# One core, a hybrid decoder block: the block tables ahead of the second gate/up pass in VectorE's order, the numbers of three blocks in one bank, and a signal of its own for block 1

## The chip, the cores and the metric

One NeuronCore of a Trainium2 chip runs the whole program. The metric is device microseconds of one execution. Each profile is of one execution, with its own time given beside it; "the span" is from its first to its last instruction. TensorE, VectorE, ScalarE, GpSimd and SyncE appear in the rows as PE, DVE, ACT, POOL and SP.

## What is computed

A decoder block on 512 tokens of width 1024, all in float32: a mixer (gated DeltaNet heads beside causal pooling, one output projection) and behind it a mixture of 32 experts, of which each token takes 4. Cut to the part that the change touches:

```
logits = xt @ w_router + b_router              # 512 x 32
top_val, top_idx = lax.top_k(logits, 4)
gates = softmax(top_val)
for each expert e, for the tokens that chose it:
    gu   = xb @ w_gate_up[e] + b_gate_up[e]      # 1024 -> 2048
    gate = minimum(gu[:, :1024], 7); up = clip(gu[:, 1024:], -7, 7)
    act  = (up + 1) * gate * sigmoid(1.702 * gate)
    y    = (act @ w_down[e] + b_down[e]) * gate weight
out = x + sum over the 4 choices
```

Each expert has 8 MB of gate/up weights and 4 MB of down weights, 403 MB for all 32; they are read once each.

## The kernel before

**The mixture.** Tokens are handled in blocks of 32 slots, each block of one expert. A block's 1024 columns of work are spread over the four quarters of TensorE, 32 slots each. For a block, TensorE adds the bias (`gate_up_bias`), makes the gate/up products (`gate_up`, 8 units of weights, in two halves of the output columns, the second half four units behind the first), gathers the tokens of the next block but one with a 0/1 matrix `hot` (`gather`), reads that block's weights and row numbers out with the same matrix (`numbers`), and makes the down products (`down`, 4 units). VectorE makes the matrices (`make_hot`), the SwiGLU of each half (`swiglu_half`, five instructions, one sigmoid on ScalarE between them), the transposes and the block's row numbers (`slots_of`). GpSimd scatters the result rows to memory.

**The weights.** They come through a ring of 20 units of 1 MB, 12 units an expert. SyncE issues all of them, in one order written by hand: first the units of the first expert and some of the second, into places of the ring as the mixer's data leaves them, then, after three loads that wait for `tab_ok` (units 15, 18 and 19, the rest of the second expert's gate/up), the refills. A refill waits until TensorE has used the unit that lies in its place for the last time (`w_used`, at expert 0 also `side_ps`), and until the unit four ahead of it has landed.

**The first expert.** It gets at least three blocks. Blocks 0 and 1 are written out ahead of the loop: gate/up of block 0 into banks 0 and 3, of block 1 into banks 4 and 5 ("the second pass"), and their down products come later, together, in `down_late`, behind the loop that runs block 2. Their SwiGLU results lie in `actT_first`.

**The tables.** Which expert a block belongs to, in which order the experts are visited, and how many units have been used by then, is worked out on the chip in chains of small VectorE instructions, each waiting for the one before. First, from the counts of the experts: `key`, `kcol`, `pml` (lines 1307 to 1325). Then TensorE's `counts_spread` brings them into order (bank 6), a second chain (lines 1332 to 1352) follows, then TensorE's `tables_turned` (bank 6 again), and two VectorE instructions write the table (lines 1360 and 1361), which gives `tab_ok`. SyncE's loads, GpSimd's scatter, ScalarE's and TensorE's loops wait for it.

**Order on the engines.** Each engine runs its instructions in the order in which they are written. On TensorE, the work that goes between the units of the second pass is given by the dictionary `between`: key 4 is what comes after the first half of unit 4 and the second half of unit 0, and so on. Semaphores that the change touches: `actt_ok` (SwiGLU halves transposed; block g's bias waits for 2g of them), `act_side` (a step count between ScalarE, VectorE and GpSimd), `idx_ps` (sets of numbers made), `slot_ok` (sets of numbers read), `hot_ok` (matrices made), `tab_ps` (the two TensorE steps of the tables).

Of the kernel before, what the change touches and what calls it, by code (L numbers as in the profile page):

```python
# [32 lines left out]
SLOTS = 32  # L33
# [20 lines left out]
def moe_block(nc, x, attn_norm_w, w_in, conv_w, a_log, dt_bias, dn_norm_w, pool_w, pool_scale, w_out,  # L54
# [3 lines left out]
    with ctx:  # L58
# [165 lines left out]
        def gu_bank(half):  # L224

            return (0, 3)[half]
# [115 lines left out]
        def _(sp):  # L342
# [81 lines left out]
            sp.wait_ge(gi_ok, 1)  # L424
            sp.wait_ge(idx_ps, FIRST)
            for n in (15, *range(HOMES, RING)):
                load_unit(n // NU, n % NU, n)
# [40 lines left out]
        def _(pool):  # L468
# [127 lines left out]
            def scatter_late(i):  # L596

                link(G.tensor_tensor(rowi_first[i], rowj_first[i], qcol[:, :], ALU.add))
                pool.wait_ge(act_side, i + 2)
                G.indirect_dma_start(  # L600
                    out=pair_rows, out_offset=bass.IndirectOffsetOnAxis(ap=rowi_first[i], axis=0),
                    in_=ys_first[i], in_offset=None, bounds_check=T * TOPK * Q, oob_is_err=False).then_inc(late_out, 16)
# [254 lines left out]
        def _(dve):  # L857
# [3 lines left out]
            def step(ins, s, count):  # L861

                ins.then_inc(s, 1)
                dve.wait_ge(s, count)
# [392 lines left out]
            def slots_of_first(i):  # L1257

                dve.wait_ge(idx_ps, i + 1)
                step(V.tensor_reduce(wslot_first[i], ps[:, 7, 0:6].rearrange("p (n c) -> p c n", n=3), AX.X, ALU.add),  # L1260
                     info_step, i * 2 + 1)
                V.tensor_scalar(rowj_first[i], wslot_first[i][:, 1:2], OOB, float(Q), ALU.add,
                                ALU.mult).then_inc(info_step, 1)
                dve.wait_ge(info_step, i * 2 + 2)
                V.tensor_copy(sm[:, 38 + i:39 + i], wslot_first[i][:, 0:1]).then_inc(slot_ok, 1)

            def swiglu_half(g, half, done, b, to=actT):
# [14 lines left out]
                V.transpose(to[:, half], act_[:, half]).then_inc(actt_ok, 1)  # L1282
# [6 lines left out]
            step(V.tensor_tensor(hot_2, slots_at(2 * SLOTS), mine_first, ALU.is_equal), hot_ok, 3)  # L1289
# [36 lines left out]
            swiglu_half(0, 0, None, gu_bank(0), actT_first[0])  # L1326
            swiglu_half(0, 1, NU, gu_bank(1), actT_first[0])
            slots_of_first(0)
            rows_T(3)
            slots_of_first(1)  # L1330
# [21 lines left out]
            step(V.tensor_reduce(ebc[:, 0:1], key[:, 1, :], AX.X, ALU.add), ebc_ok, 2)  # L1352
            link(V.tensor_copy(tab[0:1, VISIT:VISIT + E], key[0:1, 0, :]))
# [4 lines left out]
            swiglu_half(1, 0, None, 4, actT_first[1])  # L1358
# [3 lines left out]
            swiglu_half(1, 1, 2 * NU, 5, actT_first[1])  # L1362
# [51 lines left out]
        def _(pe):  # L1414
# [435 lines left out]
            def numbers(free, hot=hot, gie=gie):  # L1850

                if free is not None:
                    pe.wait_ge(slot_ok, free)
                for b in range(TB):
                    last = mm(ps[:, 7, 0:6], hot[:, b].rearrange("p q s -> p (q s)"), gie[:, b], start=b == 0,
                              stop=b == TB - 1)
                last.then_inc(idx_ps, 1)
# [40 lines left out]
            def down_late():  # L1898

                pe.wait_ge(actt_ok, 4)  # L1900
# [36 lines left out]
            def expert_block(g, e):  # L1937
# [6 lines left out]

            gather(1, None, first_hot, landing=True)
# [7 lines left out]
                4: [counts_spread, lambda: (pe.wait_ge(gi_ok, 1), numbers(None, first_hot, gip[:, :, 0, :]))],  # L1953
                6: [lambda: gather(3, 2, hot_2)],
                9: [lambda: numbers(1, hot, gip[:, :, 0, :])]})
            numbers(2, hot_2, gip[:, :, 0, :])
            tables_turned()
# [36 lines left out]
```

## Time and profile before

| | |
|---|---|
| median of 3 runs | 1330.66 us (1330.34 to 1333.33) |
| the profiled execution's own time | 1332.22 us |
| its span | 1330.4 us |
| mean granted clock of TensorE | 0.979 |
| TensorE busy | 95% of the span |
| chain that ended last | DMA 50%, PE 45%, DVE 3% of the span |

The mixture takes the span from some 300 us on. The shares of the chain say which engine the end waited for at each moment, not who was busy; TensorE and the DMA engines are both busy nearly all of that time.

### The profile page before, as it was taken

The page shows a single profiled execution, that of the slowest core. Times are in us where ns is not written, and L with a number is a line of the kernel's source. Part 1 is how long each engine was busy: PE and PEld are TensorE (multiplying, and loading weights), DVE is VectorE, ACT ScalarE, POOL GpSimd, SP SyncE. Part 2 cuts the span into 40 slices and gives each one's busy share as a digit, 9 for nine tenths or more (in the row PEclk, how much of TensorE's full clock was granted, in tenths as well). Part 3 has the DMA queues.
Part 4 walks back from the last instruction along what each step waited for, and adds up shares of the span by engine and source line. Part 5 has one row for each costly group of instructions (what it writes and reads, how often), then busy time and mean ns, then how long its engine had stood idle before and what let it go on. Part 6 is the DMA issues. An engine that isn't in the chain of part 4 may idle for free.

```text
span 1330.4 us, 52680 instructions
## 1 busy us (share of the span) xinstructions
PE 1262.1 (95%) x21816; PEld 743.6 (56%) x21817; DVE 525.5 (39%) x1738; ACT 191.0 (14%) x439; POOL 160.7 (12%) x265
## 2 busy tenths in 40 slices
PE   7999999997999999999999999999999999988892
PEld 4446655444566656656655666656656655654451
DVE  6454223346233433433433433433433433422328
ACT  3431123332000000000000000000000000000002
POOL 4100420122110111011010111011011011001000
PEclk9999999999999999999999999999999999999886
DMA  6453131517999999999999999999999999999996
GB/s 221 143 189 128 33 141 55 203 49 286 405 397 417 414 411 417 412 416 413 418 412 418 405 417 416 417 410 418 413 412 417 410 416 411 417 417 418 418 420 252
DMA packets 96889, 455.73 MB, mean 343 GB/s; under 512 B 11058, under 2 KB 23019, under 8 KB 63499
## 3 DMA queue, kind: packets, MB, share of 16 engines
q1 hardware_dynamic: 92784, 445.69, 83.1%
q0 software_dynamic: 3888, 8.40, 1.7%
q8 instruction: 86, 1.41, 0.4%
q14 instruction: 25, 0.20, 0.0%
q10 hardware_dynamic: 106, 0.04, 0.0%
HBM read 432.53 MB, written 23.27 MB: 343 GB/s over the span
## 4 chain that ended last, share of the span: by engine, by line
DMA 50%; PE 45%; DVE 3%; issue 1%; SPq 0%; ACT 0%; DVEq 0%
DMA ring<-in_w_gate_up_dram 30%; DMA ring<-in_w_down_dram 20%; PE ps L1880 14%; PE ps L1456 11%; PE ps L1932 6%; PE ps L1476 4%; PE ps L1846 2%; PE ps L1517 2%; DVE ring L1401 1%; PE ps L1510 1%; PE ps L1872 1%; PE ps L1912 1%; DMA ring<-in_x_dram 0%; DVE ring L1409 0%; DVE ring L1404 0%
## 5 line engine op out<-in xcount | busy, mean ns | idle before, releaser
L1880 PE MATMUL ps<-ring,cat 128*32 128x256 f32 x9856 | 557.3, 384 | 8.0 <-DMA ring<-in_w_gate_up_dram 8.0
L1880 PEld LDWEIGHTS ps<-ring,cat 128*32 128x32 f32 x9856 | 307.1, 111 | 228.2 <-DMA ring<-in_w_gate_up_dram 10.9
L1932 PE MATMUL ps<-ring,cat 128*32 128x256 f32 x4800 | 278.3, 381 | 16.0 <-DMA ring<-in_w_down_dram 15.4
L1932 PEld LDWEIGHTS ps<-ring,cat 128*32 128x32 f32 x4800 | 142.3, 110 | 122.8 <-DMA ring<-in_w_down_dram 20.1
L1456 PE MATMUL ps<-hbuf,ring 128*128 128x512 f32 x320 | 147.7, 607 | 1.7 <-DVE hbuf L905 1.7
L1250 DVE TENSOR_REDUCE wslot<-ps 128x2 f32<-128x6 f32 x75 | 12.3, 164 | 324.6 <-ACT cat L834 323.1
L591 POOL DMA_INDIRECT pair_rows_dram<-cat,rowi x73 | 72.8, 997 | 456.5 <-ACT cat L834 456.5
L826 ACT ACTIVATE cat<-cat 128x128 f32<-128x128 f32 x154 | 47.7, 310 | 535.5 <-DVE cat L1274 535.5
L1846 PE MATMUL ps<-hbuf,cat 128*32 128x256 bf16 x2432 | 105.0, 273 | 0.0
L1274 DVE TENSOR_SCALAR cat<-ps 128x128 f32<-128x128 f32 x154 | 44.9, 291 | 138.5 <-PE ps L1880 138.4
L1456 PEld LDWEIGHTS ps<-hbuf,ring 128*128 128x128 f32 x320 | 58.8, 191 | 68.3 <-issue 65.9
L834 ACT ACTIVATE cat<-ps,wslot 128x256 f32<-128x256 f32 x75 | 35.6, 475 | 372.6 <-PE ps L1932 372.6
L1846 PE MATMUL ps<-aux,cat 128*32 128x256 bf16 x1216 | 87.2, 273 | 0.0
L1846 PEld LDWEIGHTS ps<-hbuf,cat 128*32 128x32 bf16 x2432 | 66.8, 97 | 15.7
L587 POOL TENSOR_TENSOR rowi<-rowj,qcol 128x1 int32<-128x1 int32 x75 | 15.4, 205 | 423.7 <-DMA pair_rows_dram<-cat,rowi 394.0
L1369 DVE COPY selu<-E 96x32 bf16 x75 | 13.3, 178 | 124.8 <-issue 124.8
L1476 PE MATMUL ps<-ring,cat 128*128 128x512 f32 x128 | 58.5, 600 | 2.3 <-DVE ring L1165 1.4
L1374 DVE TENSOR_TENSOR cat<-iotaf,rank 128x512 bf16 x75 | 51.9, 693 | 12.0 <-DVE gie L1370 12.0
L1282 DVE STREAM_TRANSPOSE cat<-cat 128x128 f32<-128x128 f32 x154 | 48.0, 312 | 5.2
L1278 DVE SCALAR_TENSOR_TENSOR cat<-cat 128x128 f32<-128x128 f32 x154 | 45.0, 292 | 5.3
L1281 DVE TENSOR_TENSOR cat<-cat 128x128 f32<-128x128 f32 x154 | 45.0, 292 | 5.2
L1275 DVE TENSOR_SCALAR cat<-ps 128x128 f32<-128x128 f32 x154 | 43.1, 280 | 0.0
(354 smaller groups left out, 809.8 us busy)
## 6 DMA issues: line engine op xcount, KB each, us to landing
ring<-in_w_gate_up_dram SPq DMA_DIRECT2D x256, 1024.0 KB, 10.0
ring<-in_w_down_dram SPq DMA_DIRECT2D x128, 1024.0 KB, 10.1
ring<-in_w_in_dram SPq DMA_DIRECT2D x10, 1024.0 KB, 6.3
pair_rows_dram<-cat SPq DMA_DIRECT2D x4, 2048.0 KB, 11.0
ring<-pair_rows_dram SPq DMA_DIRECT2D x4, 2048.0 KB, 18.5
ring<-in_w_out_dram SPq DMA_DIRECT2D x1, 4096.0 KB, 12.7
ring<-in_x_dram SPq DMA_DIRECT2D x4, 512.0 KB, 5.2
x_rows_dram<-ring SPq DMA_DIRECT2D x2, 1024.0 KB, 11.0
```

What stands on the lines that cost most here:

```text
L591: G.indirect_dma_start(out=into, out_offset=bass.IndirectOffsetOnAxis(ap=rowi[:, 0:1], axis=0), in_=ys, in_offset=None, bounds_check=limit ...
L826: A(sg[:, half], gc[:, half], ACT.Sigmoid, scale=ALPHA).then_inc(sg_ok, 1)
L1274: V.tensor_scalar(gc[:, half], ps[:, b, 0:P], LIMIT, None, ALU.min).then_inc(gc_ok, 1)
L1278: step(V.scalar_tensor_tensor(out=uc[:, half], in0=uc[:, half], scalar=1.0, in1=gc[:, half], op0=ALU.add, op1=ALU.mult), uc_step, n * 2 + 2)
L1281: step(V.tensor_tensor(act_[:, half], uc[:, half], sg[:, half], ALU.mult), act_ok, n + 1)
L1282: V.transpose(to[:, half], act_[:, half]).then_inc(actt_ok, 1)
L1374: step(V.tensor_tensor(hot[:, :, :, :], slots, mine, ALU.is_equal), hot_ok, count)
L1456: last = mm(bank(m % 2), win[:, piece % 3, k, m % 2 * P:(m % 2 + 1) * P], hT[:, k, :], start=k == 0, stop=k == KD - 1)
L1476: last = mm(bank(n % 2), catT[:, k, b * P:(b + 1) * P], wout[:, k, 512 * half:512 * (half + 1)], start=i == 0, stop=i == KD - 1)
L1846: last = mm(ps[SLOTS * q:SLOTS * (q + 1), 2, 0:QD].rearrange("p (j i) -> p j i", i=SLOTS), hot[:, b, 0, :], rows, start=b == 0 and n == 0, ...
L1880: last = mm(ps[SLOTS * q:SLOTS * (q + 1), banks[half], 0:2 * P].rearrange("p (s j i) -> p s j i", s=2, j=4), x[:, SLOTS * u:SLOTS * (u + 1 ...
L1932: last = mm(ps[SLOTS * q:SLOTS * (q + 1), 1, 0:QD], actT[:, c // 4, SLOTS * (c % 4):SLOTS * (c % 4 + 1)], w[:, i, q * QD:(q + 1) * QD], st ...
```

## The change

VectorE does the second chain of the tables before the SwiGLU of blocks 0 and 1 and no longer behind that of block 0; the matrix `hot_2` is made between the two chains; the numbers of blocks 0 and 1 are read out behind both blocks' first halves. TensorE's `counts_spread` comes after the first half of unit 0, all three sets of numbers come after unit 7 into different columns of bank 7 (columns 8, 16 and 0), without a wait for the set before, and `tables_turned` comes ahead of the pass's last two halves. Block 0's second half counts for three on `actt_ok`, and block 1's two halves are told on `act_side` instead, for which `down_late` and the late scatters now wait. SyncE issues units 18 and 19 ahead of 15, and only 15 waits for the three sets of numbers.

```diff
@@ sync
             sp.wait_ge(gi_ok, 1)
+            for n in range(HOMES, RING):
+                load_unit(n // NU, n % NU, n)
             sp.wait_ge(idx_ps, FIRST)
-            for n in (15, *range(HOMES, RING)):
+            for n in (15,):
                 load_unit(n // NU, n % NU, n)
@@ gpsimd, scatter_late
-                pool.wait_ge(act_side, i + 2)
+                pool.wait_ge(act_side, i + 4)
@@ vector, slots_of_first
-                dve.wait_ge(idx_ps, i + 1)
-                step(V.tensor_reduce(wslot_first[i], ps[:, 7, 0:6].rearrange("p (n c) -> p c n", n=3), AX.X, ALU.add),
+                dve.wait_ge(idx_ps, FIRST)
+                step(V.tensor_reduce(wslot_first[i], ps[:, 7, 8 * i + 8:8 * i + 14].rearrange("p (n c) -> p c n", n=3), AX.X, ALU.add),
...
-            def swiglu_half(g, half, done, b, to=actT):
+            def swiglu_half(g, half, done, b, to=actT, told=actt_ok, by=1):
...
-                V.transpose(to[:, half], act_[:, half]).then_inc(actt_ok, 1)
+                V.transpose(to[:, half], act_[:, half]).then_inc(told, by)
...
-            step(V.tensor_tensor(hot_2, slots_at(2 * SLOTS), mine_first, ALU.is_equal), hot_ok, 3)
...
-            swiglu_half(0, 0, None, gu_bank(0), actT_first[0])
-            swiglu_half(0, 1, NU, gu_bank(1), actT_first[0])
-            slots_of_first(0)
-            rows_T(3)
-            slots_of_first(1)
+            step(V.tensor_tensor(hot_2, slots_at(2 * SLOTS), mine_first, ALU.is_equal), hot_ok, 3)
             dve.wait_ge(tab_ps, 1)
...
             step(V.tensor_reduce(ebc[:, 0:1], key[:, 1, :], AX.X, ALU.add), ebc_ok, 2)
+            swiglu_half(0, 0, None, gu_bank(0), actT_first[0])
+            rows_T(3)
...
-            swiglu_half(1, 0, None, 4, actT_first[1])
             dve.wait_ge(tab_ps, 2)
             link(V.tensor_copy(tab[0:1, E + 1:USED], ps[0:1, 6, 0:2 * P]))
             step(V.tensor_scalar(tab[0:1, USED:VISIT], nbf[0:1, 2, :], float(NU), float(-NU), ALU.mult, ALU.add), tab_ok, 1)
-            swiglu_half(1, 1, 2 * NU, 5, actT_first[1])
+            swiglu_half(0, 1, NU, gu_bank(1), actT_first[0], by=3)
+            swiglu_half(1, 0, None, 4, actT_first[1], told=act_side)
+            for i in range(2):
+                slots_of_first(i)
+            swiglu_half(1, 1, 2 * NU, 5, actT_first[1], told=act_side)
@@ tensor
-            def numbers(free, hot=hot, gie=gie):
+            def numbers(free, hot=hot, gie=gie, at=0):
...
-                    last = mm(ps[:, 7, 0:6], hot[:, b].rearrange("p q s -> p (q s)"), gie[:, b], start=b == 0,
+                    last = mm(ps[:, 7, at:at + 6], hot[:, b].rearrange("p q s -> p (q s)"), gie[:, b], start=b == 0,
...
-                pe.wait_ge(actt_ok, 4)
+                pe.wait_ge(act_side, 3)
...
+            def numbers_first():
+
+                pe.wait_ge(gi_ok, 1)
+                for i, one in enumerate((first_hot, hot, hot_2)):
+                    numbers(None, one, gip[:, :, 0, :], (8, 16, 0)[i])
...
-                4: [counts_spread, lambda: (pe.wait_ge(gi_ok, 1), numbers(None, first_hot, gip[:, :, 0, :]))],
-                6: [lambda: gather(3, 2, hot_2)],
-                9: [lambda: numbers(1, hot, gip[:, :, 0, :])]})
-            numbers(2, hot_2, gip[:, :, 0, :])
-            tables_turned()
+                0: [counts_spread],
+                5: [lambda: gather(3, 2, hot_2)],
+                7: [numbers_first],
+                9: [tables_turned]})
```

The order in the program, at three places. A row is line, operation, what it writes and reads, shape and the semaphores it waits for; `x3` is three alike. A float32 matmul of these rows is two in the trace. Line numbers of the changed kernel are two higher here and there.

VectorE at the end of the first chain, before: behind the two copies into `pml` stands the first SwiGLU half of block 0.

```order
L1324 COPY ring<-ring 128x128 [waits dve_step]
L1325 COPY ring<-ring 128x128 [waits dve_step]
L1274 TENSOR_SCALAR cat<-ps 128x128 [waits gu_half,ebc_ok]
L1275 TENSOR_SCALAR cat<-ps 128x128
L1278 SCALAR_TENSOR_TENSOR cat<-cat 128x128 [waits gc_ok,uc_step]
L1281 TENSOR_TENSOR cat<-cat 128x128 [waits sg_ok,uc_step]
```

The same place now: `hot_2` (the 128x512 one) and at once the second chain, which waits for TensorE's `counts_spread`.

```order
L1325 COPY ring<-ring 128x128 [waits dve_step]
L1326 COPY ring<-ring 128x128 [waits dve_step]
L1327 TENSOR_TENSOR ring<-iotaf,rank 128x512 [waits ebc_ok]
L1329 COPY ring<-ps 128x32 [waits tab_ps,hot_ok]
L1330 COPY ring<-ps 128x32 [waits dve_step]
```

The second chain has moved ahead of both halves of block 0 and both sets of row numbers.

VectorE where the table is written (`tab`), before: one half of block 1 stands ahead of it, the other half behind it.

```order
L1274 TENSOR_SCALAR cat<-ps 128x128 [waits gu_half,dve_step]
L1275 TENSOR_SCALAR cat<-ps 128x128
L1278 SCALAR_TENSOR_TENSOR cat<-cat 128x128 [waits gc_ok,uc_step]
L1281 TENSOR_TENSOR cat<-cat 128x128 [waits sg_ok,uc_step]
L1282 STREAM_TRANSPOSE cat<-cat 128x128 [waits act_ok]
L1360 CAST tab<-ps 1x256 [waits tab_ps]
L1361 TENSOR_SCALAR tab<-ring 1x32 [waits dve_step]
L1274 TENSOR_SCALAR cat<-ps 128x128 [waits w_used,tab_ok]
L1275 TENSOR_SCALAR cat<-ps 128x128
```

The same place now: behind the table come the second half of block 0 and the first of block 1 (and then both `slots_of_first` and the second half of block 1).

```order
L1358 CAST tab<-ps 1x256 [waits tab_ps,dve_step]
L1359 TENSOR_SCALAR tab<-ring 1x32 [waits dve_step]
L1276 TENSOR_SCALAR cat<-ps 128x128 [waits w_used,tab_ok]
L1277 TENSOR_SCALAR cat<-ps 128x128
L1280 SCALAR_TENSOR_TENSOR cat<-cat 128x128 [waits gc_ok,uc_step]
L1283 TENSOR_TENSOR cat<-cat 128x128 [waits sg_ok,uc_step]
L1284 STREAM_TRANSPOSE cat<-cat 128x128 [waits act_ok]
L1276 TENSOR_SCALAR cat<-ps 128x128 [waits gu_half]
L1277 TENSOR_SCALAR cat<-ps 128x128
```

Three halves now stand behind the table, where one stood.

TensorE at the end of the second pass, before: the numbers (128x6) wait for the reading of the set before (`slot_ok`), and `tables_turned` (1x128) comes last.

```order
L1855 MATMUL ps<-gip,cat 128x6 [waits slot_ok]
L1855 MATMUL ps<-gip,cat 128x6 x3
L1880 MATMUL ps<-ring,cat 32x256 [waits slot_in6]
L1880 MATMUL ps<-ring,cat 32x256 x3
L1880 MATMUL ps<-ring,cat 32x256 [waits slot_in7]
L1880 MATMUL ps<-ring,cat 32x256 x3
L1855 MATMUL ps<-gip,ring 128x6 [waits slot_ok]
L1855 MATMUL ps<-gip,ring 128x6 x3
L1832 MATMUL ps<-ring 1x128 [waits ebc_ok]
L1832 MATMUL ps<-ring 1x128
```

The same place now.

```order
L1857 MATMUL ps<-gip,cat 128x6 x4
L1857 MATMUL ps<-gip,ring 128x6 x4
L1882 MATMUL ps<-ring,cat 32x256 [waits slot_in4]
L1882 MATMUL ps<-ring,cat 32x256 x3
L1882 MATMUL ps<-ring,cat 32x256 [waits slot_in5]
L1882 MATMUL ps<-ring,cat 32x256 x3
L1834 MATMUL ps<-ring 1x128 [waits ebc_ok]
L1834 MATMUL ps<-ring 1x128
L1882 MATMUL ps<-ring,cat 32x256 [waits slot_in6]
L1882 MATMUL ps<-ring,cat 32x256 x3
L1882 MATMUL ps<-ring,cat 32x256 [waits slot_in7]
L1882 MATMUL ps<-ring,cat 32x256 x3
```

`tables_turned` has two halves of gate/up behind it, and the waits for `slot_ok` are gone.

## Rows read from the trace of the kernel before

**Rows 1.** The page: GB/s that the DMA engines moved, in 40 equal slices.

```profile
GB/s 221 143 189 128 33 141 55 203 49 286 405 397 417 414 411 417 412 416 413 418 412 418 405 417 416 417 410 418 413 412 417 410 416 411 417 417 418 418 420 252
```

**Rows 2.** Busy time by stretch (columns in the first row), around the first loop block.

```profile
core 0: us, PE busy (x) PEld busy (x) DVE busy (x) ACT busy (x) POOL busy (x), PEclk, DMA share, GB/s
324.00:328.00 4.00, 1.67 (x32) 0.75 (x24) 2.90 (x17) 0.00 (x0) 0.00 (x0) 1.00 0.07 29
328.00:332.00 4.00, 0.95 (x4) 0.34 (x4) 3.53 (x17) 0.62 (x2) 0.00 (x0) 0.57 0.00 0
332.00:336.00 4.00, 3.10 (x36) 1.56 (x40) 1.42 (x7) 0.00 (x0) 0.19 (x1) 0.50 0.86 334
336.00:340.00 4.00, 4.00 (x56) 1.81 (x52) 0.99 (x3) 0.00 (x0) 0.00 (x0) 0.65 1.01 418
372.00:376.00 4.00, 4.00 (x83) 3.03 (x77) 2.37 (x8) 0.31 (x1) 0.18 (x1) 1.00 0.79 269
```

**Rows 3.** The chain that ended last: start us, us, what.

```profile
332.54 0.32 DVE cat L1282
...
332.90 0.61 PE ps L1872 x5
333.52 9.59 PE ps L1880 x121
343.10 1.31 PE ps L1846 x40
...
369.49 5.19 PE ps L1880 x96
...
374.84 11.50 DMA ring<-in_w_down_dram
...
1278.15 10.37 DMA ring<-in_w_down_dram
```

**Rows 4.** VectorE in order of time: start us, us, what [idle before, releaser].

```profile
311.56 0.45 DVE L1244 STREAM_TRANSPOSE cat<-ps 128x256 f32<-128x256 f32 x1 [0.22 <-PE ps L1846]
...
316.12 0.23 DVE L1325 COPY ring<-ring 128x128 f32<-128x128 f32 x1
...
324.51 0.16 DVE L1260 TENSOR_REDUCE sm<-ps 128x2 f32<-128x6 f32 x1 [1.46 <-PE ps L1855]
...
324.97 0.18 DVE L1332 COPY ring<-ps 128x32 f32<-128x32 f32 x1
...
330.75 0.37 DVE L1360 CAST tab<-ps 1x256 int32<-1x256 f32 x1
331.16 0.17 DVE L1361 TENSOR_SCALAR tab<-ring 1x32 int32<-1x32 f32 x1
...
334.38 0.16 DVE L1250 TENSOR_REDUCE wslot<-ps 128x2 f32<-128x6 f32 x1 [1.53 <-issue]
...
337.35 0.69 DVE L1374 TENSOR_TENSOR cat<-iotaf,rank 128x512 bf16 x1 [0.16 <-DVE gie L1370]
```

**Rows 5.** TensorE in order of time, from the second pass to the loop.

```profile
315.65 0.41 PE L1872 MATMUL ps<-cat,selu 96*32 96x256 bf16 x8
...
318.58 0.63 PE L1825 MATMUL ps<-ring 32*128 32x32 f32 x4
319.14 0.26 PE L1855 MATMUL ps<-gip,aux 128*128 128x6 bf16 x4
319.32 1.93 PE L1880 MATMUL ps<-ring,cat 128*32 128x256 f32 x32
...
328.47 0.95 PE L1832 MATMUL ps<-ring 128*1 128x128 f32 x4 [2.81 <-DVE ring L1352]
...
342.94 0.39 PE L1846 MATMUL ps<-hbuf,cat 128*32 128x256 bf16 x8
```

**Rows 6.** SyncE's queue: the first load behind `tab_ok`.

```profile
331.36 0.81 SPq L364 DMA_DIRECT2D ring<-in_w_gate_up_dram  x2
```

**Rows 7.** TensorE in order of time, two waits for weights near the end.

```profile
1185.27 4.48 PE L1880 MATMUL ps<-ring,cat 128*32 128x256 f32 x48 [1.77 <-DMA ring<-in_w_gate_up_dram]
...
1247.38 2.80 PE L1880 MATMUL ps<-ring,cat 128*32 128x256 f32 x48 [1.74 <-DMA ring<-in_w_gate_up_dram]
```

## The prediction

> **What bounds the kernel now.** I read the slices of the page first. From the eleventh slice on (a slice is 33.3 us) the transfers run at 400 to 420 GB/s until the last one [rows 1], so the mixture is a stream of weights that hardly pauses, and what matters is when it starts and where it pauses. The stretches show the one large pause: from 324 to 332 us the DMA share is 0.07 and then 0.00 [rows 2]. The loads that end it are the three behind `tab_ok`; the first leaves SyncE at 331.36 [rows 6], 0.03 us after the second table instruction ends (331.16 + 0.17) [rows 4]. In the same stretch TensorE waits 2.81 us for the second table chain [rows 5], is then idle until 332.90, and its clock is granted at 0.57, 0.50 and 0.65, which is a mixture of its two levels, 1.2 and 2.4 GHz [rows 2]. The chain that ended last goes through the same place: the last SwiGLU half of VectorE until 332.86, then TensorE's block 2, 0.61 us of bias and 9.59 us of gate/up at the low clock [rows 3]. TensorE carries the chain until 374.69 (369.49 + 5.19 and a step), where SyncE issues a refill, and from 374.84 it is almost all transfers, up to the last at 1278.15 [rows 3]. From 372 to 376 the transfers moved only 269 GB/s, because refills waited for TensorE's blocks [rows 2, 3]. So the end hangs on two starts: that of the stream (331.36) and that of block 2 on TensorE (332.90), and TensorE has the last word at 372.
>
> **The change, step by step.** I rebuild the stretch from 315.65, where the second pass begins [rows 5]. The unit of gate/up work is a matmul at 5.19 / 96 = 0.054 us [rows 3], eight to a half of a unit.
>
> *Start of the pass.* Before, bias and 48 matmuls lay between 315.65 and 318.58 [rows 5]; with 40 of them taken off (2.16 us), `counts_spread` may start at 316.42. Its input is ready when the copy of line 1325 ends, 316.12 + 0.23 = 316.35 [rows 4]: no wait. It takes 0.56 us (318.58 to 319.14) [rows 5], until 316.98. Meanwhile VectorE makes `hot_2`, 0.69 us as its twin of the same shape at 337.35 [rows 4], until 317.07, so it costs the second chain some 0.05 us. At its old place `hot_2` saved nothing that counts: VectorE waits for TensorE soon after, at 311.56 for 0.22 us [rows 4], and now waits there 0.9.
>
> *Second chain.* Before, from 324.97 [rows 4] until TensorE was released at 328.47 [rows 5], 3.50 us; now from 317.10 to 320.60. Behind it come one half, `rows_T` (0.45) [rows 4] and the five small table rows. Before, one half and those five lay between 328.47 and 330.75, 2.28 us; so VectorE stands ready at 320.60 + 2.28 + 0.45 = 323.33.
>
> *TensorE until `tables_turned`.* From 316.98: 56 matmuls, 3.03 us, to 320.01; the gather, 1.31 [rows 3], to 321.32; 32 matmuls, 1.73, to 323.05; three sets of numbers, 0.18 each (319.14 to 319.32) [rows 5], to 323.59; 16 matmuls, 0.87, to 324.46. For `tables_turned` the trace has 0.95 us [rows 5], most of it at the low clock; the nearest row at the full one is `counts_spread`, 0.63 [rows 5]. I take the middle, 0.80, and keep 0.63 and 0.95 as bounds. VectorE reads at 325.26, so it waits 1.9 us there: its own list isn't the limit, TensorE's is. The two table instructions take 0.58 us (330.75 to 331.33) [rows 4]: `tab_ok` at 325.84, and SyncE's first load at 325.87, **5.5 us earlier**. That units 18 and 19 go ahead of 15 costs nothing: the numbers are made at 323.59, before `tab_ok`, and the first user is block 3, behind all of block 2 and `down_late`.
>
> *Start of block 2.* A half takes 1.52 us (331.33 to 332.86) [rows 3, 4]. With block 0's second half `actt_ok` reaches 4 at 327.36, and TensorE's bias begins at 327.40 instead of 332.90: 5.5 us. TensorE has 16 matmuls behind `tables_turned`, to 326.1, so it idles 1.3 us instead of 2.81 and 3.48.
>
> *What is late next.* Block 2's gate/up ends at 327.40 + 0.41 [rows 5] + 128 x 0.054 = 334.73, at the full clock. The gather behind it needs `hot_ok` 4 from VectorE. There, two halves and two sets of row numbers (0.46 each, 324.51 to 324.97) [rows 4] are still ahead: 327.36 + 1.52 + 0.92 + 1.52 = 331.32, against 332.86. Then 1.53 us of register loads until line 1250, and 3.66 us from 334.38 to the end of the matrix (337.35 + 0.69) [rows 4]: 336.51, against 338.04. This is a **new wait** of 1.8 us on TensorE. The gather starts at 336.55 instead of 342.94 [rows 5]: **6.4 us earlier**. The 5.5 of the start and the 2.9 of the lost clock are more than this, and the wait takes the rest. Queued behind the gather are block 2's down products, `down_late` and block 3, all moved by the same 6.4; `down_late`'s new wait for `act_side` is met at 331.3, ten us ahead.
>
> *Which of the two starts counts at 372.* The stream gains 5.5, TensorE 6.4. In the stretch from 372 to 376 the stream stood still for (418 - 269) / 418 x 4 = 1.4 us for want of TensorE [rows 2], so it may fall behind by that much before it decides; it falls behind by 0.9 at most. TensorE decides, and the sum is 6.4. From there on all is the same work in the same order.
>
> *Elsewhere nothing:* GpSimd's late scatters wait for a count that is higher by just the two signals that were added, and SyncE's loads ahead of `tab_ok` are as they were.
>
> The profiled execution: span 1330.4 - 6.4 = 1324.0, and its own time, 1332.22, becomes 1325.8. It lies 1.6 us above the median of the runs, 1330.66, which becomes **1324.3**. The bounds of `tables_turned` move it by 0.2 us, an unfilled array at the gather by as much.
>
> **Rivals.**
>
> *A, the clock falls in the new wait.* Near the end TensorE waited 1.77 us for a weight, and the next 48 matmuls took 4.48 us; after a wait of 1.74 us the same 48 took 2.80 [rows 7]. So a wait of this length loses 1.68 us, or nothing. Ours is 1.8 us. It would take 1.68 from the 6.4: 4.7, and 1326.0. For it speaks that there are already two idle stretches within ten us, against it that the first, 1.3 us, is shorter than either row. [...]
>
> *B, the clock falls already ahead of block 2,* in the 1.3 us. Then the gate/up takes its old 0.61 + 9.59 us [rows 3] and ends at 337.60 instead of 343.10: 5.5, with VectorE's matrix ready by then; 1325.2.
>
> *C, the tables do not come much earlier,* because TensorE is held in the pass by what was put ahead of them (the gather needs `hot_2`, the numbers need GpSimd's `gi_ok`), and reaches `tables_turned` only at the pass's end. Then only the wait of 2.81 us [rows 5] is saved: 1327.9, not to be told from no change. By the sum above, `hot_2` is ready 2.9 us before the gather; C needs an error in my order of events.
>
> *D, slower.* One mechanism: the new wait at the gather puts TensorE into the low clock and keeps it there through block 2's down products, `down_late` and block 3. Each us at the low clock loses half a us of full work. Before, the low stretch was (0.43 + 0.50 + 0.35) x 2 x 4 = 10.2 us long [rows 2]; again as long, but wholly filled with work, it would take 5.1 of the 6.4 us. Slower than before it is from 12.8 us on, and by 4.0 us only from 20.8: 1334.7. Against it: the work behind the gather is dense, and the low stretch near the end was short (1.68 us lost) [rows 7].
>
> **Numbers.** Less than 0.3%, 4.0 us, can't be told from no change here: that is from 1326.7 to 1334.7. Chances: as worked out 0.50, A 0.27, B 0.08, C 0.11, D 0.04. The likeliest, with its bounds, lies between 1323.3 and 1325.2 (1325.2 if the stream's 5.5 decides after all, 1323.3 if the clock and the wait cost less than reckoned). Up to A and B it reaches 1326.0, and the runs before spread from 0.3 below to 2.7 above their median; with room for this and for C the range is 1322.6 to 1327.9. Faster: the likeliest, B and most of A, some of which the spread carries over 1326.7: 0.80. Same: C and the rest of A: 0.16. Slower: 0.04.
>
> **What would show it.** The DMA pause should shrink to some 2.5 us, with the first load near 325.9; `tables_turned` near 324.5 with no wait; block 2's bias near 327.4; a wait of TensorE for VectorE's matrix, near 2 us, ahead of the gather at 336.5; the full clock from 328 to 340; block 3's bias 6.4 us earlier than before, and the last transfer by as much. I am wrong if `tab_ok` comes after 327.5, if TensorE waits for the counts in the second pass by more than 0.3 us, if the low clock shows between 336 and 350, or if the last transfer gains less than block 3 did, which would say that the stream, not TensorE, decides.

## The result, and the profile after

| | before | after |
|---|---|---|
| median of 6 runs | 1331.1 us (1327.68 to 1333.33) | 1322.44 us (1321.93 to 1324.87) |
| the profiled execution's own time, its span | 1332.22, 1330.4 us | 1323.36, 1321.5 us |
| mean granted clock of TensorE | 0.979 | 0.984 |

The ratio, which is estimated from all the runs and is not the quotient of the two medians, is 0.9939, with a 95% interval from 0.9924 to 0.9954: 8.1 us faster, between 6.1 and 10.1. Forecast were 6.4 us and 1324.3. The direction and the mechanism up to the gather came out. The size was too small, and the median lies 0.16 us below the lower end of the range, 1322.6.

Times in the two profiles can't be set side by side as they stand, for the second pass of the changed kernel begins at 314.11 and not at 315.65. Those 1.54 us don't come from the change, which leaves TensorE's order ahead of that pass as it was. They come from the mixer, 300 us earlier: the same eight matmuls of the first projection, behind the same wait of 1.66 us, took 5.37 us in one execution and 3.67 in the other, and the granted clock from 14 to 18 us was 0.64 and 0.51 in the first and 1.00 in the second. TensorE in order of time, first of before, then of after:

```profile
13.54 5.37 PE L1456 MATMUL ps<-hbuf,ring 128*128 128x512 f32 x8 [1.66 <-DVE hbuf L905]
```

```profile
13.70 3.67 PE L1458 MATMUL ps<-hbuf,ring 128*128 128x512 f32 x8 [1.66 <-DVE hbuf L907]
```

Of the ten profiles of this study three (before, and the third and sixth experiment) start the second pass between 315.27 and 315.65, seven between 313.64 and 314.11. These three, and no others, show the low clock in the mixer, the third and the sixth at another place than before, near 122 us (last section). So below every place is counted from the start of the second pass of its own profile, and "earlier" means that.

TensorE after, in order of time (the rows that answer to [rows 5]):

```profile
314.11 0.41 PE L1874 MATMUL ps<-cat,selu 96*32 96x256 bf16 x8
...
314.88 0.63 PE L1827 MATMUL ps<-ring 32*128 32x32 f32 x4
...
321.63 0.25 PE L1857 MATMUL ps<-gip,aux 128*128 128x6 bf16 x4
321.75 0.24 PE L1857 MATMUL ps<-gip,cat 128*128 128x6 bf16 x4
321.85 0.24 PE L1857 MATMUL ps<-gip,ring 128*128 128x6 bf16 x4
...
322.91 0.49 PE L1834 MATMUL ps<-ring 128*1 128x128 f32 x3
...
325.88 0.40 PE L1874 MATMUL ps<-cat,selu 96*32 96x256 bf16 x8 [1.51 <-DVE cat L1284]
326.11 7.08 PE L1882 MATMUL ps<-ring,cat 128*32 128x256 f32 x128
334.73 0.40 PE L1848 MATMUL ps<-hbuf,cat 128*32 128x256 bf16 x8 [1.54 <-DVE cat L1376]
...
347.05 0.39 PE L1874 MATMUL ps<-cat,selu 96*32 96x256 bf16 x8
```

Block 2's gate/up before, for comparison:

```profile
333.31 9.80 PE L1880 MATMUL ps<-ring,cat 128*32 128x256 f32 x128
```

`counts_spread` (L1827) runs without a wait, and so does `tables_turned` (L1834), ahead of which 2.81 us were waited. Block 2's bias (325.88) comes 5.49 us earlier, after a wait of 1.51 us for the SwiGLU of block 0; its gate/up takes 7.08 us, not 9.80. The new wait is there, 1.54 us for VectorE's matrix (L1376), and the gather behind it comes 6.67 us earlier.

VectorE after (to [rows 4]):

```profile
315.61 0.19 DVE L1329 COPY ring<-ps 128x32 f32<-128x32 f32 x1 [0.29 <-PE ps L1827]
...
318.88 0.19 DVE L1349 TENSOR_REDUCE ring<-ring 128x1 f32<-128x32 f32 x1
...
323.61 0.41 DVE L1358 CAST tab<-ps 1x256 int32<-1x256 f32 x1 [1.96 <-PE ps L1834]
324.06 0.17 DVE L1359 TENSOR_SCALAR tab<-ring 1x32 int32<-1x32 f32 x1
...
333.99 0.69 DVE L1376 TENSOR_TENSOR cat<-iotaf,rank 128x512 bf16 x1 [0.16 <-DVE gie L1372]
```

The second chain runs from 315.61 to 319.07. VectorE then waits 1.96 us for `tables_turned`, and the table stands at 324.23. SyncE's queue sends the first load at once (to [rows 6]), and the first refills 5.3 us behind it:

```profile
324.26 1.28 SPq L364 DMA_DIRECT2D ring<-in_w_gate_up_dram  x3
329.52 4.04 SPq L364 DMA_DIRECT2D ring<-in_w_down_dram  x4
```

The stretches (columns as in [rows 2]):

```profile
324.00:328.00 4.00, 2.49 (x49) 1.32 (x48) 3.52 (x19) 0.62 (x2) 0.00 (x0) 1.00 0.64 223
328.00:332.00 4.00, 4.00 (x83) 2.23 (x76) 1.90 (x10) 0.31 (x1) 0.08 (x1) 1.00 1.01 422
332.00:336.00 4.00, 2.46 (x72) 1.61 (x64) 2.18 (x8) 0.31 (x1) 0.11 (x1) 1.00 1.00 403
336.00:340.00 4.00, 4.00 (x87) 2.28 (x80) 1.80 (x7) 0.31 (x1) 0.00 (x0) 1.00 1.03 413
...
364.00:368.00 4.00, 4.00 (x102) 3.33 (x95) 2.27 (x9) 0.62 (x2) 0.18 (x1) 1.00 0.96 377
372.00:376.00 4.00, 4.00 (x84) 2.37 (x80) 1.05 (x7) 0.47 (x1) 0.99 (x1) 1.00 1.03 415
```

The clock is granted at 1.00 in all of them, and the standstill at 372 (269 GB/s in [rows 2]) is gone but for a dip to 377 in one stretch.

A smaller standstill of before has gone too, which [rows 2] don't show: from 340 to 344, behind a block 2 at the low clock, 339 GB/s. Over the first 50 us of the stream, counted from the first load behind the table, the mean rose from 385 to 400 GB/s. That is 1.8 us of transfers at 415 GB/s (an estimate from these lines), of which the standstill at 372 is the greater part. Two stretches of before, then one of after:

```profile
340.00:344.00 4.00, 4.00 (x100) 2.49 (x96) 2.16 (x8) 0.62 (x2) 0.00 (x0) 1.00 0.91 339
331.36:381.36 50.00, 47.70 (x904) 29.05 (x908) 15.39 (x59) 4.07 (x11) 5.20 (x9) 0.93 0.96 385
```

```profile
324.26:374.26 50.00, 46.95 (x949) 29.35 (x952) 19.04 (x79) 5.16 (x14) 5.55 (x10) 1.00 0.99 400
```

The last load of weights, in the chain that ended last (to the last row of [rows 3]):

```profile
1269.53 10.23 DMA ring<-in_w_down_dram
```

It lands at 1279.76; before it was 1278.15 + 10.37 = 1288.52. That closes the account of the two spans, 8.9 us: 1.54 in the mixer; 5.56 because the first load leaves 10.15 us behind the start of the second pass and not 15.71; 1.66 because the stream, from the first of these loads to the last landing, takes 955.50 us and not 957.16; 0.1 in the tail behind it (41.9 before, 41.7 after). Without the mixer's share 7.4 us are left, within the interval of the ratio.

### The profile page after: what moved, and what is told of

It is laid out like the page before. It is cut to its first block, busy times and chain, and to the rows that moved or that the text cites. A ratio compares the mean times of both kernels' runs of the same rounds, so it can differ in the third digit from the quotient of the medians.

```text
span 1321.5 us, 52682 instructions
## 1 busy us (share of the span) xinstructions
PE 1257.5 (95%) x21816; PEld 742.0 (56%) x21817; DVE 521.3 (39%) x1738; ACT 190.9 (14%) x439; POOL 160.2 (12%) x265
## 3 DMA queue, kind: packets, MB, share of 16 engines
q8 instruction: 86, 1.41, 0.4%
## 4 chain that ended last, share of the span: by engine, by line
PE 59%; DMA 36%; DVE 3%; issue 1%; SPq 0%; DVEq 0%; ACT 0%
PE ps L1882 22%; DMA ring<-in_w_gate_up_dram 20%; DMA ring<-in_w_down_dram 16%; PE ps L1458 11%; PE ps L1934 9%; PE ps L1478 4%; PE ps L1848 4%; PE ps L1519 2%; DVE ring L1403 1%; PE ps L1874 1%; PE ps L1512 1%; DMA ring<-in_x_dram 1%; PE ps L1925 1%; PE ps L1914 1%; PE ps L1857 0%
## 5 line engine op out<-in xcount | busy, mean ns | idle before, releaser
L1376 DVE TENSOR_TENSOR cat<-iotaf,rank 128x512 bf16 x75 | 51.9, 693 | 12.0 <-DVE gie L1372 11.9
```

The lines of the kernel that those rows point to most:

```text
L1376: step(V.tensor_tensor(hot[:, :, :, :], slots, mine, ALU.is_equal), hot_ok, count)
```

## The experiments

The prediction had named its own weak point: if the last transfer gains less than TensorE's block 3 does, the stream decides and not TensorE. It gained more, 7.2 us against 6.98, which leaves the question open. So two theories were set against each other. **Theory E**, the prediction's verdict on this change: TensorE's blocks have the last word on the refills near 372, and the end follows block 3. **Theory S**: the stream decides; the end follows the first load behind the table and the standstills after it, and TensorE only has to be early enough not to cause one. All eight kernels, with the two of the change (places in us behind the start of the second pass, each from a single profile; "stream" is from the first load behind the table to the last landing; each experiment's ratio is to the runs of before that were made beside it, and that of the changed kernel to the 1331.1 us above):

| kernel | first load | block 3's bias | stream | last landing | median of runs, us | ratio to before (95%) |
|---|---|---|---|---|---|---|
| before | 15.71 | 39.92 | 957.16 | 972.87 | 1330.2 (29 and 17 runs) | |
| after | 10.15 | 32.94 | 955.50 | 965.65 | 1322.44 | 0.9939 (0.9924 to 0.9954) |
| 1 signal undone | 10.15 | 36.86 | 959.83 | 969.98 | 1327.49 | 0.9978 (0.9966 to 0.9990) |
| 2 signal alone | 15.70 | 36.31 | 955.17 | 970.87 | 1328.77 | 0.9987 (0.9977 to 0.9996) |
| 3 stream held | 15.44 | 32.94 | 955.26 | 970.70 | 1328.71 | 0.9988 (0.9978 to 0.9998) |
| 4 tables at 5 | 8.26 | 31.04 | 956.54 | 964.80 | 1321.02 | 0.9929 (0.9914 to 0.9945) |
| 5 unit 15 ahead | 6.34 | 31.54 | 958.21 | 964.55 | 1320.3 | 0.9924 (0.9912 to 0.9937) |
| 6 numbers alone | 15.32 | 38.90 | 957.26 | 972.58 | 1329.91 | 0.9993 (0.9983 to 1.0002) |
| 7 load order undone | 10.15 | 32.94 | 955.56 | 965.71 | 1323.83 | 0.9948 (0.9935 to 0.9960) |
| 8 half in the idle time | 10.08 | 31.44 | 956.80 | 966.88 | 1323.1 | 0.9945 (0.9932 to 0.9958) |

**3, the stream held.** TensorE and VectorE as in the changed kernel; SyncE's loads behind the table wait in addition until block 1's second half is done, some 5 us later.

```diff
             sp.wait_ge(gi_ok, 1)
+            sp.wait_ge(act_side, 3)
             for n in range(HOMES, RING):
```

> The changed kernel with SyncE held: the three loads behind tab_ok wait also for block 1's second half (act_side 3), so the stream starts 15.4 us after the start of the second pass, nearly as before (15.7; changed 10.2), while TensorE and VectorE keep the changed order and block 2's gather its 20.6. Theory E: the time of the changed kernel, at most 1 us more. Theory S: only 2 to 2.5 us below before, some 5 us slower than the changed kernel.

Measured: 1328.71 us against 1330.18, 1.5 us faster than before, not 7 or 8. TensorE in order of time, one stretch (columns as in [rows 2]), and the last load in the chain:

```profile
315.50 0.41 PE L1875 MATMUL ps<-cat,selu 96*32 96x256 bf16 x8
...
336.13 0.40 PE L1849 MATMUL ps<-hbuf,cat 128*32 128x256 bf16 x8 [1.54 <-DVE cat L1377]
```

```profile
328.00:332.00 4.00, 4.00 (x80) 2.22 (x76) 2.58 (x13) 0.31 (x1) 0.00 (x0) 1.00 0.08 12
```

```profile
1275.98 10.22 DMA ring<-in_w_down_dram
```

The gather stands 20.63 us behind the start of the pass, as in the changed kernel (20.62), even its wait is the same 1.54 us; block 3 follows at the same 32.94. The stream begins 5.3 us later (12 GB/s from 328 to 332), and the last load lands at 970.70, 5.05 us later than in the changed kernel. A TensorE that is 6.7 us early keeps 1.5 us when the loads are late. Theory E falls. The prediction's own rule, that the smaller of the two gains counts, does not fall with it: here the stream is the smaller one by construction.

**8, a half in the idle time.** The other way round: the stream as in the changed kernel, TensorE earlier still. VectorE does block 0's second half in its wait of 1.96 us ahead of the table, and not behind it.

```diff
+            swiglu_half(0, 1, NU, gu_bank(1), actT_first[0], by=3)
             dve.wait_ge(tab_ps, 2)
...
-            swiglu_half(0, 1, NU, gu_bank(1), actT_first[0], by=3)
             swiglu_half(1, 0, None, 4, actT_first[1], told=act_side)
```

> The changed kernel with block 0's second half ahead of VectorE's wait for tables_turned, in the 1.96 us in which it idles there. Block 2's bias can start 1.4 us earlier on TensorE, and the matrix for the gather comes 1.4 to 1.5 us earlier; tab_ok and the loads stay at 10.1 us after the start of the pass. Theory E: 1.4 us faster than the changed kernel, and the last transfer ends 1.4 us earlier, counted from the start of the second pass. Theory S: 0 to 0.3 us.

Measured: 1323.1 us, ratio 0.9945: no gain over the changed kernel. TensorE in order of time:

```profile
313.65 0.41 PE L1874 MATMUL ps<-cat,selu 96*32 96x256 bf16 x8
...
323.86 0.40 PE L1874 MATMUL ps<-cat,selu 96*32 96x256 bf16 x8
...
332.78 0.40 PE L1848 MATMUL ps<-hbuf,cat 128*32 128x256 bf16 x8 [1.61 <-DVE cat L1376]
```

Block 2's bias no longer waits and the gather comes at 19.13, 1.5 us earlier than in the changed kernel. The stream doesn't follow: over its first 50 us it moves 402 GB/s where the changed kernel's moves 400, some 0.2 us of transfers. TensorE then hands its lead back, because the weights aren't there yet. In the changed kernel it waits 0.74 us for a weight at 408.42, its first such wait behind the table (before had none until 479); here it waits 0.38 us at 405.60 and 1.40 at 407.05. The changed kernel, then the eighth experiment:

```profile
409.16 1.07 PE L1934 MATMUL ps<-ring,cat 128*32 128x256 f32 x16 [0.74 <-DMA ring<-in_w_down_dram]
```

```profile
408.45 1.78 PE L1934 MATMUL ps<-ring,cat 128*32 128x256 f32 x16 [1.40 <-DMA ring<-in_w_down_dram]
```

```profile
323.73:373.73 50.00, 48.39 (x979) 30.41 (x980) 18.07 (x76) 4.85 (x13) 6.89 (x10) 1.00 0.99 402
408.00:412.00 4.00, 3.54 (x40) 2.02 (x44) 0.55 (x4) 0.47 (x1) 0.28 (x1) 0.58 1.01 416
424.00:428.00 4.00, 4.00 (x80) 2.27 (x76) 1.54 (x7) 0.19 (x1) 0.99 (x1) 1.00 0.78 260
428.00:432.00 4.00, 4.00 (x104) 2.61 (x92) 2.57 (x10) 0.62 (x2) 0.21 (x1) 1.00 0.88 312
```

That is Theory S. The last landing by itself doesn't show it: it comes at 966.88, 1.2 us later than in the changed kernel, but in this execution the clock fell behind the wait of 1.40 us (0.58 from 408 to 412), and the stream then stood still for TensorE (260 and 312 GB/s from 424 to 432, where the changed kernel had 368 and 417), some 2 us by the same estimate. The times alone don't show it either: five runs at 1323.1 against six at 1322.44, or against the six of experiment 7 at 1323.83, hardly exclude a gain of 1.4 us.

In the five profiles without a large standstill or a fall of the clock (the changed kernel and experiments 2, 3, 4 and 7) the stream takes 955.2 to 956.5 us, so differences of a microsecond in it are not read from single profiles.

**2, the signal alone.** The order of before, but block 0's second half counts for three and block 1's halves are told on `act_side`.

```diff
...
-            swiglu_half(0, 1, NU, gu_bank(1), actT_first[0])
+            swiglu_half(0, 1, NU, gu_bank(1), actT_first[0], by=3)
...
-            swiglu_half(1, 0, None, 4, actT_first[1])
+            swiglu_half(1, 0, None, 4, actT_first[1], told=act_side)
...
-                pe.wait_ge(actt_ok, 4)
+                pe.wait_ge(act_side, 3)
```

> The kernel before with the signal alone: block 0's second half counts for three on actt_ok, block 1's halves are told on act_side. Tables, numbers and loads in their old order. Block 2's bias can start when tables_turned is through, some 14 us after the start of the second pass instead of 17.3; VectorE's matrix for the gather comes as before, at 22.4; the gather at 22.5 to 24 instead of 27.3. The stream of weights starts as before, 15.7. Theory E: 3 to 5 us faster than before. Theory S: only the pause of the transfers near 372 us goes, 1.4 to 1.9 us.

Measured: 1328.77 us, 1.4 us faster than before. Two stretches:

```profile
328.00:332.00 4.00, 4.00 (x44) 2.02 (x48) 2.82 (x11) 0.53 (x2) 0.00 (x0) 0.50 0.31 98
...
372.00:376.00 4.00, 4.00 (x84) 2.35 (x88) 0.35 (x2) 0.12 (x1) 0.00 (x0) 1.00 1.02 410
```

The first load leaves at 15.70, as before; TensorE's block 2 begins 3.2 us earlier, still at the low clock (0.50), and block 3 3.6 us earlier. What comes of it at the end is the standstill at 372: 410 GB/s in place of 269, the stream 2.0 us shorter. With the stream's start where it was, an earlier TensorE gave back no more than that, as Theory S had it.

**1, the signal undone.** The changed kernel with `actt_ok` for both blocks, one for each half, as before.

```diff
...
-            swiglu_half(0, 1, NU, gu_bank(1), actT_first[0], by=3)
-            swiglu_half(1, 0, None, 4, actT_first[1], told=act_side)
+            swiglu_half(0, 1, NU, gu_bank(1), actT_first[0])
+            swiglu_half(1, 0, None, 4, actT_first[1])
...
-            swiglu_half(1, 1, 2 * NU, 5, actT_first[1], told=act_side)
+            swiglu_half(1, 1, 2 * NU, 5, actT_first[1])
...
-                pe.wait_ge(act_side, 3)
+                pe.wait_ge(actt_ok, 4)
```

> The changed kernel with only the signal undone: block 1's halves count on actt_ok again, block 2's bias waits for all four halves, down_late for the fourth. Tables and loads as changed. Block 2's bias has to wait until VectorE's last half, 3.6 us later than in the changed kernel (15.4 us after the start of the second pass on TensorE instead of 11.8), and TensorE idles 5 us ahead of it, so the clock should fall and the gate/up take 9.6 to 9.8 us instead of 7.1. The gather then starts 25 to 26 us after the start of the pass (before 27.3, changed 20.6). Theory E (TensorE's block 2 sets the end): 1.5 to 2.5 us of the gain stay. Theory S (the start of the stream of weights sets the end): the stream still starts 5.5 us earlier, but runs dry after its three units, since the next places are free only with block 2; 2 to 3.5 us stay. Rival N (the signal is worth nothing, the order of the tables is all): the time of the changed kernel, 8 us below before.

Measured: 1327.49 us, 2.7 us faster than before. TensorE, SyncE's queue and one stretch:

```profile
329.25 0.62 PE L1874 MATMUL ps<-cat,selu 96*32 96x256 bf16 x8 [5.08 <-DVE cat L1284]
```

```profile
324.06 1.28 SPq L364 DMA_DIRECT2D ring<-in_w_gate_up_dram  x3
334.94 1.16 SPq L364 DMA_DIRECT2D ring<-in_w_down_dram  x2
```

```profile
332.00:336.00 4.00, 4.00 (x64) 1.92 (x60) 0.99 (x3) 0.00 (x0) 0.00 (x0) 0.82 0.27 108
```

The stream starts as early as in the changed kernel, and then runs dry. Its refills need the places that block 2's gate/up leaves, block 2 waits 5.08 us for both halves of block 1 and runs at the low clock behind that; from the third load to the first refill nothing is issued for some 9.6 us. The stream is 4.3 us longer than in the changed kernel, and of 5.56 us of earlier start 2.9 reach the last landing. So the signal alone is worth 1.4 us, the tables without the signal 2.7, and both together 7.4 to 8.1: more than the sum, because each removes a wait that takes back what the other gains.

**4, the tables at 5, and 5, unit 15 ahead.** If the stream decides, its start is what to move. In the fourth kernel `tables_turned` follows the gather at once:

```diff
-                5: [lambda: gather(3, 2, hot_2)],
-                7: [numbers_first],
-                9: [tables_turned]})
+                5: [lambda: gather(3, 2, hot_2), tables_turned],
+                7: [numbers_first]})
```

> The changed kernel with tables_turned right behind the gather in the second pass (key 5 instead of 9). VectorE waits 1.96 us for it in the changed kernel; the wait goes, tab_ok, the first load and the matrix for the gather come 1.9 us earlier. Both theories: 1.5 to 2 us faster than the changed kernel. Rival: the stream and TensorE are no longer what decides, no change.

The fifth puts the numbers ahead of it too, and SyncE issues unit 15, the expert of which the second chain already knows, ahead of the rest of the table:

```diff
-            sp.wait_ge(tab_ok, 1)
             sp.wait_ge(gi_ok, 1)
-            for n in range(HOMES, RING):
-                load_unit(n // NU, n % NU, n)
+            sp.wait_ge(ebc_ok, 3)
             sp.wait_ge(idx_ps, FIRST)
             for n in (15,):
                 load_unit(n // NU, n % NU, n)
+            sp.wait_ge(tab_ok, 1)
+            for n in range(HOMES, RING):
+                load_unit(n // NU, n % NU, n)
...
+            step(V.tensor_copy(tab[0:1, VISIT:VISIT + E], key[0:1, 0, :]), ebc_ok, 3)
             swiglu_half(0, 0, None, gu_bank(0), actT_first[0])
             rows_T(3)
-            link(V.tensor_copy(tab[0:1, VISIT:VISIT + E], key[0:1, 0, :]))
...
-                5: [lambda: gather(3, 2, hot_2), tables_turned],
-                7: [numbers_first]})
+                5: [lambda: gather(3, 2, hot_2), numbers_first, tables_turned]})
```

> The kernel with tables_turned behind the gather, with two more steps for the stream alone: the copy of the visiting order (line 1352 of the changed kernel) stands right behind the second chain, the three sets of numbers right behind the gather, and unit 15, whose place these two have left by then, is loaded without a wait for tab_ok. It should leave 6.4 us after the start of the second pass (changed kernel 11.0, its first load 10.2), units 18 and 19 at 8.3. TensorE's block 2 and gather stay where the kernel with tables_turned at 5 has them. Theory S (the start of the stream sets the end): the pause of the transfers goes but for less than 1 us; 1 to 2 us faster than with tables_turned at 5 (1321.0), 2.5 to 3.5 faster than the changed kernel. Theory E (block 2 on TensorE sets the end): as with tables_turned at 5.

Measured: 1321.02 and 1320.3 us (1320.02 to 1321.78). The fifth is the best kernel of the study; on the chip on which it ran, the seventh and the eighth took 1323.83 and 1323.1. SyncE's queue of the fourth, then of the fifth, and a late stretch of the fifth:

```profile
322.23 1.28 SPq L364 DMA_DIRECT2D ring<-in_w_gate_up_dram  x3
```

```profile
319.98 2.76 SPq L364 DMA_DIRECT2D ring<-in_w_gate_up_dram  x3
```

```profile
360.00:364.00 4.00, 4.00 (x83) 3.03 (x76) 1.53 (x6) 0.25 (x1) 0.83 (x1) 1.00 0.83 278
```

In the fourth the first load is 1.9 us earlier than in the changed kernel and the last landing 0.85; where the other microsecond went these rows don't show. In the fifth it is 1.9 us earlier again, the landing only 0.25: the stream stands still between 360 and 364 (278 GB/s), where its refills wait for TensorE's block once more. There the two theories meet: with the stream nearly 4 us earlier than in the changed kernel, TensorE decides at that place (read from this stretch; no run held TensorE alone there). Whether the 0.7 us between the medians of the two are real these runs don't settle; the ranges overlap.

**6, the numbers alone.** The kernel of before, with the three sets of numbers made at key 7 into columns 8, 16 and 0 of the bank without waits, and read together.

```diff
...
-                4: [counts_spread, lambda: (pe.wait_ge(gi_ok, 1), numbers(None, first_hot, gip[:, :, 0, :]))],
+                4: [counts_spread],
                 6: [lambda: gather(3, 2, hot_2)],
-                9: [lambda: numbers(1, hot, gip[:, :, 0, :])]})
-            numbers(2, hot_2, gip[:, :, 0, :])
+                7: [numbers_first]})
             tables_turned()
```

> The kernel before with the numbers alone: three sets in different columns of bank 7 behind unit 7, without waits between them, and both readings behind the transposed rows; counts_spread, the tables, the signal and the loads as before. VectorE gets to the second chain some 0.4 us earlier. Both theories: 0 to 0.5 us faster than before, not to be told from no change.

Measured: 1329.91 us against 1330.19, ratio 0.9993 with 1 inside its interval: no change that these runs can tell. The first load moved by 0.4 us.

**7, the order of the loads undone.** The changed kernel, with units 15, 18 and 19 in this order, all behind the numbers.

```diff
-            for n in range(HOMES, RING):
-                load_unit(n // NU, n % NU, n)
             sp.wait_ge(idx_ps, FIRST)
-            for n in (15,):
+            for n in (15, *range(HOMES, RING)):
```

> The changed kernel with SyncE's order undone: 15, 18, 19, all behind the three sets of numbers. These are made 2 us before tab_ok. Both theories: the time of the changed kernel within 0.5 us.

Measured: 1323.83 us (1320.37 to 1326.18), the last landing at 965.71 against 965.65: no cost and no gain of the order of the three loads shows.

## Why the prediction was right, and where it was not

**The steps up to the gather held within 0.3 us.** Counted from the start of the second pass, predicted and measured: `counts_spread` 0.77 and 0.77; the end of the second chain 4.95 and 4.96; `tables_turned` 8.81 and 8.80; VectorE's wait for it 1.9 and 1.96; the table 10.19 and 10.12; block 2's bias 11.75 and 11.77; the end of its gate/up 19.08 and 19.08; the gather 20.90 and 20.62. The 0.80 us taken for `tables_turned` measured 0.70 (322.91 to VectorE's 323.61), inside the bounds of 0.63 and 0.95. TensorE's wait ahead of block 2 was 1.51, not 1.3, and the new wait 1.54, not 1.8.

**The rivals.** A and B didn't happen: the clock stayed at 1.00 through both waits. Of the two rows that priced A, that of 1185.27 [rows 7] would have cost 1.7 us and that of 1247.38 nothing, and nothing is what came. In all six kernels that have this wait (1.31 to 1.61 us: the changed one and experiments 3, 4, 5, 7 and 8) the clock stayed, so it was not a single lucky execution. C and D are refuted by the first load and by the full clock from 336 to 340.

**The step that failed is "Which of two starts counts at 372".** It read: "TensorE decides, and the sum is 6.4. From there on all is the same work in the same order." TensorE gained more than its start: 6.67 at the gather, 6.98 at block 3, and 7.67 where the gate/up behind block 3's begins (360.07, not 369.28). Of the 1.00 us between the first and the last of these, 0.75 are two stops of TensorE, which the profile of before releases by nothing that it shows ("issue") and which aren't in the profile after. Before, then after:

```profile
355.57 0.40 PE L1872 MATMUL ps<-cat,selu 96*32 96x256 bf16 x8 [0.15 <-issue]
...
368.22 0.84 PE L1932 MATMUL ps<-ring,cat 128*32 128x256 f32 x10 [0.60 <-issue]
...
369.28 6.91 PE L1880 MATMUL ps<-ring,cat 128*32 128x256 f32 x124
```

```profile
360.07 6.91 PE L1882 MATMUL ps<-ring,cat 128*32 128x256 f32 x124
```

The allowance that the stream had, 1.4 us from the one stretch at 372, left out the stretches from 340 to 344 (339 GB/s) and from 368 to 372 (399 GB/s). By the first 50 us the stream recovered 1.8, by the whole of it 1.66 (957.16 to 955.50). With these the same comparison comes out the other way: the stream gains 5.56 + 1.66 = 7.2, TensorE 7.7, and the smaller one counts. The wait of TensorE for a weight at 408.42, which before had not, says the same, and so do experiments 3 and 8. The rule that the smaller of the two gains counts was right; the sizes put into it were 0.3 us (stream) and 1.3 us (TensorE) short. That 6.4 still lies near 7.2 is in part luck: it was worked out as TensorE's gain, and the stream's, which counted, happens to be of nearly the same size. The chain that ended last would not have told: after the change too it runs through TensorE's blocks from 334.73 to 377.08, while the stream moves 403 to 422 GB/s but for the one dip.

The sign that the prediction gave for this error, the last transfer gaining less than block 3, was badly chosen. It gained 7.2 us and block 3's bias 6.98, and still the stream decided, since the larger of TensorE's two stops lay behind that bias.

**The sum.** 7.2 for 6.4 would have given 1323.5 for the median, within the stated range. The rest, down to 1322.44, is no more than the spread of the runs: the interval of the ratio holds 7.2. Over all ten kernels the median lies 355.8 to 358.1 us behind the last landing, so the landing accounts for them within 1.2 us either way; block 3's bias doesn't: it is the same 32.94 in kernels of 1322.44 and of 1328.71.

**What stays open:** why the two stops of 0.15 and 0.60 us were there before. One of 0.19 to 0.53 us stands at the second place in the first, sixth and seventh experiment too, one of 0.24 at the first place in the fifth, and none in the others.

## What to carry to other kernels

Where two resources are both busy nearly all the time, work out the gain of each up to the place where they next meet, and count the smaller; the standstills that go away are part of the gain of the one that had waited, all of them and not only the largest. Here some half a microsecond decided which it is, so test it by holding one back with the other left alone, and by hurrying one alone, and look where the hurried one waits: two kernels settled here what the chain of waits could not. And an early start of a stream is worth only as much as the places that come free behind it; move the user of those places with it.

## What the runs showed of the hardware

Idle times of nearly the same length leave TensorE's clock at 2.4 GHz or drop it to 1.2. Behind 1.51 and 1.54 us (after), 1.61 us (experiment 8) and 1.40, 1.56 and 1.41 us (experiment 3, for weights, 402 to 415 us) it stayed. Behind 1.77 us [rows 7] and behind 1.40 us (experiment 8, at 408) it fell. Behind the same 1.66 us in the mixer it fell in one execution and stayed in the others.

It also fell with no idle time in the rows. In the third and the sixth experiment it dropped near 122 us, behind 64 matmuls of a single column (2.03 us), and the next eight took 5.40 us; in the changed kernel the same eight, behind the same 64, took 3.70. Experiment 3, then after:

```profile
120.33 2.03 PE L1733 MATMUL ps<-ring 128*64 128x1 f32 x64
122.30 5.40 PE L1459 MATMUL ps<-hbuf,ring 128*128 128x512 f32 x8
```

```profile
122.59 3.70 PE L1458 MATMUL ps<-hbuf,ring 128*128 128x512 f32 x8
```

Either fall in the mixer is worth some 1.5 us of one execution, as much as the whole gain of the second or third experiment, and shows only if the places ahead of the change are compared as well.

Three sets of four small matmuls (128x6) in one bank start 0.12 and 0.10 us apart (321.63, 321.75, 321.85) where one set followed by gate/up had taken 0.18 [rows 5].
